# Seven half-size products in place of eight for the gated up projections of four SwiGLU layers, with the operand and result sums on VectorE

## The diff under test

In chunks 2 to 10 of the four SwiGLU blocks, a chunk (512 output channels by 1024) and `hT` (1024 by 256 tokens) are each cut into quarters, and the product is made of seven products of quarters, 56 matmuls of 128 columns. VectorE forms the four sums of weight quarters per chunk (`up_left_dve`), the four sums of `hT` quarters per block (`up_right_dve`), and the seven sums of results (`up_out_dve`); ScalarE copies the first product and later takes the SiLU in place. The conditioning slices are spread over up and down projections: seven in the up and seven in the down projection of blocks 0 and 1, six in block 2, instead of eleven, four, eleven, one and seven. A slice in an up projection is summed in two halves in two chunks. At the start, slices 0 and 2 are loaded and summed first, and chunks 0 and 1 are multiplied over the first half of the contraction (`first_halves_pe`) before slices 1 and 3 are needed. Semaphore counts shift accordingly.

```diff
+        def ada_sum_dve(dve, a, first=0, last=KT):
+
+            w, turn = ada_slot(a), ada_turn(a)
+            if first == 0:
+                if turn >= 2:
+                    dve.wait_ge(ada_reduced, turn - 1)
+                dve.wait_ge(ada_loaded[a if a < 4 else a % 2], 16 if a < 4 else 16 * (a // 2))
+                dve.tensor_scalar(ada_sum[:, turn % 2, :], w[:, 0, :], silu_c[:, 0:1], None, ALU.mult).then_inc(ada_step, 1)
+            for k in range(max(first, 1), last):
+                dve.wait_ge(ada_step, 8 * turn + k)
+                dve.scalar_tensor_tensor(out=ada_sum[:, turn % 2, :], in0=w[:, k, :], scalar=silu_c[:, k:k + 1], in1=ada_sum[:, turn % 2, :], op0=ALU.mult, op1=ALU.add).then_inc(ada_step, 1)
...
         def norm_dve(dve, gain, shift):
...
-            for a in range(4):
-                ada_sum_dve(dve, a)
-            for a in range(4):
-                ada_take_dve(dve, a, 4 + a)
-
-            dve.wait_ge(norm_pe_done, 2)
-            dve.wait_ge(ada_taken, 4)
-            dve.wait_ge(start_pool_done, 4)
-            for t in range(TT):
-                for k in range(0, 4):
-                    last = dve.tensor_scalar(hT[:, k, t * P:(t + 1) * P], psf[:, 1024 * t + k * P:1024 * t + (k + 1) * P], gain[:, k:k + 1], shift[:, k:k + 1], ALU.mult, ALU.add)
-            last.then_inc(norm_dve_done, 1)
-
-            dve.wait_ge(norm_act_done, 5)
-            dve.wait_ge(norm_dve_done, 7)
+            for half in range(2):
+                for a in (half, half + 2):
+                    ada_sum_dve(dve, a)
+                for a in (half, half + 2):
+                    ada_take_dve(dve, a, ada_bank(4 + a if half == 0 else a - 1))
+                if half == 0:
+                    dve.wait_ge(norm_pe_done, 2)
+                    dve.wait_ge(start_pool_done, 4)
+                dve.wait_ge(ada_taken, 2 * half + 2)
+                for k in range(4 * half, 4 * half + 4):
+                    last = dve.tensor_scalar(hT[:, k, 0:P], psf[:, k * P:(k + 1) * P], gain[:, k:k + 1], shift[:, k:k + 1], ALU.mult, ALU.add)
+                last.then_inc(norm_dve_done, 1)
+
+            dve.wait_ge(norm_act_done, 6)
+            dve.wait_ge(norm_dve_done, 8)
...
         def down_pe(pe, i, before, c0, nk, ada=(), kc0=None, ki=0, late=None, then=None, seven=None, taken=None):
...
                 for k in range(4):
+                    if ada and (j, k) in ((0, 2), (1, 0), (1, 2), (2, 2), (3, 0)):
+                        if (j, k) == (0, 2):
+                            pe.wait_ge(*then)
+                        a = ada[((0, 2), (1, 0), (1, 2), (2, 2), (3, 0)).index((j, k))]
...
+                    if ada and t == 0:
+                        a = ada[c - nc + 7]
+                        ada_reduce_pe(pe, a, ada_bank(6 + a % 2))
...
+        def up_block(j, at):
+
+            if at == 6 and j < 10:
+                return ps[:, 3, SEQ * (1 - j % 2):SEQ * (1 - j % 2) + SEQ]
+            return ps[:, 4 * (1 - j % 2) + at // 2, SEQ * (at % 2):SEQ * (at % 2) + SEQ]
...
+        def up_left_dve(dve, n, c0, j):
+
+            w = arrived(dve, c0 + j).rearrange("p (k c) -> p k c", k=KT)
+            a11, a12, a21, a22 = w[:, 0:4, 0:SEQ], w[:, 4:8, 0:SEQ], w[:, 0:4, SEQ:512], w[:, 4:8, SEQ:512]
+            s1, s2, s4 = (up_left_part(part) for part in range(3))
+
+            if j > 2:
+                dve.wait_ge(gated_products, up_products_count(n, j - 1, 2))
+            dve.tensor_tensor(s1, a21, a22, ALU.add).then_inc(gated_left, 1)
+            if j > 2:
+                dve.wait_ge(gated_products, up_products_count(n, j - 1, 3))
+            dve.wait_ge(gated_left, up_left_count(n, j, 1))
+            dve.tensor_tensor(s2, s1, a11, ALU.subtract).then_inc(gated_left, 1)
+            dve.tensor_tensor(a21, a11, a21, ALU.subtract).then_inc(gated_left, 1)
+            if j > 2:
+                dve.wait_ge(gated_products, up_products_count(n, j - 1, 4))
+            dve.wait_ge(gated_left, up_left_count(n, j, 2))
+            dve.tensor_tensor(s4, a12, s2, ALU.subtract).then_inc(gated_left, 1)
+
+        def up_right_dve(dve, n, i):
+
+            b11, b12, b21, b22 = hT[:, 0:4, 0:P], hT[:, 0:4, P:SEQ], hT[:, 4:8, 0:P], hT[:, 4:8, P:SEQ]
+            t1, t2, t3, t4 = (up_right_part(part) for part in range(4))
+
+            up_ready(dve, i)
+            dve.tensor_tensor(t1, b12, b11, ALU.subtract).then_inc(seven_tokens, 1)
+            dve.tensor_tensor(t3, b22, b12, ALU.subtract).then_inc(seven_tokens, 1)
+            dve.wait_ge(seven_tokens, up_right_count(n) + 1)
+            dve.tensor_tensor(t2, b22, t1, ALU.subtract).then_inc(seven_tokens, 1)
+            dve.wait_ge(seven_tokens, up_right_count(n) + 3)
+            dve.tensor_tensor(t4, b21, t2, ALU.subtract).then_inc(seven_tokens, 1)
+
+        def up_pe(pe, n, c0, j, ada, mem):
+
+            w = arrived(pe, c0 + j).rearrange("p (k c) -> p k c", k=KT)
+            s1, s2, s4 = (up_left_part(part) for part in range(3))
+            t1, t2, t3, t4 = (up_right_part(part) for part in range(4))
+
+            def product(place, left, right):
+                for m in range(2):
+                    for k in range(4):
+                        last = pe.matmul(up_block(j, place)[:, m * P:(m + 1) * P], left[:, k, m * P:(m + 1) * P], right[:, k, :], start=(k == 0), stop=(k == 3), skip_group_check=True)
+                return last
+
+            if j >= 4:
+                pe.wait_ge(gated_out, up_out_count(n, j - 2, 5))
+            elif j == 2:
+                pe.wait_ge(swiglu_dve_done, 11 * n + 1)
+            product(1, w[:, 4:8, 0:SEQ], hT[:, 4:8, 0:P])
+            product(0, w[:, 0:4, 0:SEQ], hT[:, 0:4, 0:P]).then_inc(gated_products, 1)
+            pe.wait_ge(seven_tokens, up_right_count(n) + 4)
+            pe.wait_ge(gated_left, up_left_count(n, j, 1))
+            product(2, s1, t1).then_inc(gated_products, 1)
+            pe.wait_ge(gated_left, up_left_count(n, j, 2))
+            product(3, s2, t2).then_inc(gated_products, 1)
+            if j == 2:
+                pe.wait_ge(swiglu_dve_done, 11 * n + 2)
+            pe.wait_ge(gated_left, up_left_count(n, j, 4))
+            product(5, s4, hT[:, 4:8, P:SEQ]).then_inc(gated_products, 1)
+            if j > 2:
+                pe.wait_ge(gated_out, up_out_count(n, j - 1, 4))
+            elif mem:
+                pe.wait_ge(mem_act_done, 4)
+                pe.wait_ge(mem_dve_done, 4)
+            for a in ada:
+                ada_reduce_pe(pe, a, up_ada_place(j), taken=0)
+            product(4, w[:, 4:8, SEQ:512], t4)
+            product(6, w[:, 0:4, SEQ:512], t3).then_inc(chunks_used, 1)
+
+        def up_out_dve(dve, n, c0, j):
+
+            p1, p2, p5, p6, p4, p3, p7 = (up_block(j, at).rearrange("p (m c) -> p m c", m=2) for at in range(7))
+            part, late = view(gdn_work, 0, 2, P), view(gdn_work, 256, 2, P)
+            gate, up = cbuf[:, j % 2, 0:2, 4:260], aT[:, 2 * j:2 * j + 2, :]
+
+            dve.wait_ge(chunks_used, c0 + j + 1)
+            dve.wait_ge(swiglu_act_done, up_act_count(n, j, 1))
+            dve.tensor_tensor(part, gate[:, :, 0:P], p6, ALU.add).then_inc(gated_out, 1)
+            dve.tensor_tensor(gate[:, :, 0:P], gate[:, :, 0:P], p2, ALU.add)
+            dve.wait_ge(gated_out, up_out_count(n, j, 1))
+            dve.tensor_tensor(late, part, p5, ALU.add).then_inc(gated_out, 1)
+            dve.wait_ge(gated_out, up_out_count(n, j, 2))
+            dve.tensor_tensor(gate[:, :, P:SEQ], late, p3, ALU.add).then_inc(gated_out, 1)
+            dve.tensor_tensor(part, part, p7, ALU.add).then_inc(gated_out, 1)
+            dve.wait_ge(gated_out, up_out_count(n, j, 4))
+            dve.tensor_tensor(up[:, :, P:SEQ], part, p5, ALU.add)
+            dve.tensor_tensor(up[:, :, 0:P], part, p4, ALU.add).then_inc(gated_out, 1)
...
+        def first_halves_pe(pe, c0, half):
+
+            pe.wait_ge(norm_act_done, 5 + half)
+            pe.wait_ge(norm_dve_done, 7 + 2 * half)
+            for j in range(2):
+                w = (ring[:, (c0 + j) % R, :] if half else arrived(pe, c0 + j)).rearrange("p (k c) -> p k c", k=KT)
+                for m in range(4):
+                    for k in range(4 * half, 4 * half + 4):
+                        last = pe.matmul(ps[:, 4 + 2 * j + m // 2, (m % 2) * SEQ:(m % 2 + 1) * SEQ],
+                                         w[:, k, m * P:(m + 1) * P], hT[:, k, :], start=(k == 0 and m % 2 == 0), stop=(k == KT - 1), skip_group_check=True)
+                if half:
+                    last.then_inc(chunks_used, 1)
+
         def swiglu_pe(pe, n, i, c0, ada=(), mem=False):
 
             if i is None:
-                pe.wait_ge(norm_dve_done, 8)
+                first_halves_pe(pe, c0, 0)
+                for a in (1, 3):
+                    ada_reduce_pe(pe, a, ada_bank(a - 1))
+                first_halves_pe(pe, c0, 1)
+            else:
+                first_channels_pe(pe, i, c0)
+            if mem:
+                mem_pe(pe)
```

(189 more changed lines are left out.)

82 lines of the change are left out of this document (45 added, 37 removed).

## The computation

```python
def swiglu(h, w1, w3, w2):
    return (jax.nn.silu(h @ w1) * (h @ w3)) @ w2
...
    for layer in range(DEPTH):                       # DEPTH = 2
        mod = silu_c @ w_ada[layer] + b_ada[layer]   # 1024 -> 9 * 1024
        sh1, sc1, g1, sh2, sc2, g2, sh3, sc3, g3 = [...]
        h = modulate(rmsnorm(x, norm_g[layer, 0]), sh1, sc1)
        x = x + 0.5 * g1 * swiglu(h, ffn_w1[layer, 0], ffn_w3[layer, 0], ffn_w2[layer, 0])
        ...                                          # attention
        h = modulate(rmsnorm(x, norm_g[layer, 2]), sh3, sc3)
        x = x + 0.5 * g3 * swiglu(h, ffn_w1[layer, 1], ffn_w3[layer, 1], ffn_w2[layer, 1])
```

## Where the time went without the edit

| what | value |
|---|---|
| time, median of three runs | 3716.34 us (3714.46 to 3726.11) |
| span of the profiled execution | 3717.0 us |
| TensorE matmuls (PE) busy | 3667.4 us, 99% of the span, x18452 |
| VectorE (DVE) busy | 1567.6 us, 42%, x2772 |
| ScalarE (ACT) busy | 736.1 us, 20% |
| mean granted TensorE clock | 0.998 |
| moved from memory, first three fortieths of the span | 398, 282, 199 GB/s |
| chain of waits, by engine | PE 98%; issue 1%; DVE 1%; ACT 1%; DMA 0% |

### Profiler output for the unedited kernel

The page is one execution under the profiler, slowest core; times in us unless marked ns, Lnnn a source line. Parts: engine busy times, 40 slices in busy tenths (PEclk is TensorE's granted clock), DMA queues, the critical chain, the costliest instruction groups (busy, mean ns, idle before and its releaser), DMA issues.

```text
span 3717.0 us, 42263 instructions
## 1 busy us (share of the span) xinstructions
PE 3667.4 (99%) x18452; PEld 2737.0 (74%) x18452; DVE 1567.6 (42%) x2772; ACT 736.1 (20%) x1434; POOL 15.9 (0%) x43
## 2 busy tenths in 40 slices
PE   6999999999999999999999999999999999999999
PEld 5856697785668687587957679778657977757795
DVE  5434342334420345223833236736523673432384
ACT  1003400100431044211112111133211113521110
POOL 1000000000000000000000000000000000000000
PEclk9999999999999999999999999999999999999999
DMA  9753476554324442343443334432333444334342
GB/s 398 282 199 136 172 293 242 226 196 167 127 104 159 167 150 108 119 159 125 171 159 132 119 114 168 173 140 110 114 115 113 168 173 159 114 113 159 123 178 102
DMA packets 42472, 598.74 MB, mean 161 GB/s; under 512 B 4736, under 2 KB 4752, under 8 KB 6192
## 3 DMA queue, kind: packets, MB, share of 16 engines
q1 hardware_dynamic: 41024, 589.94, 42.9%
q0 software_dynamic: 1264, 6.10, 0.4%
HBM read 594.97 MB, written 1.05 MB: 160 GB/s over the span
## 4 chain that ended last, share of the span: by engine, by line
PE 98%; issue 1%; DVE 1%; ACT 1%; DMA 0%
PE ps L600 25%; PE ps L2602 12%; PE ps L483 9%; PE ps L382 8%; PE ps L463 5%; PE ps L2060 4%; PE ps L503 3%; PE ps L2093 3%; PE ps L796 3%; PE ps L2502 3%; PE ps L1568 2%; PE ps L1588 2%; PE ps L2829 2%; PE ps L1563 2%; PE ps L813 1%; PE ps L625 1%
## 5 line engine op out<-in xcount | busy, mean ns | idle before, releaser
L600 PE MATMUL ps<-hT,ring 128*128 128x256 f32 (+1 forms) x5568 | 941.6, 331 | 3.6 <-DVE stat L324 3.6
L600 PEld LDWEIGHTS ps<-hT,ring 128*128 128x128 f32 x5568 | 855.1, 191 | 88.1 <-issue 7.7
L483 PE MATMUL ps<-ring,aT 128*128 128x512 f32 x784 | 341.1, 592 | 0.0
L483 PEld LDWEIGHTS ps<-ring,aT 128*128 128x128 f32 x784 | 147.9, 190 | 179.1 <-issue 178.9
L463 PE MATMUL ps<-ring,aT 128*128 128x512 f32 x448 | 196.1, 597 | 0.0
L1308 DVE TENSOR_TENSOR aT<-cbuf,ps 128x512 f32<-128x512 f32 x44 | 30.3, 688 | 374.7 <-ACT cbuf L1292 374.7
L223 DVE SCALAR_TENSOR_TENSOR memT<-big,silu_c,memT 128x512 f32<-128x512 f32 x238 | 179.0, 752 | 8.5
L2060 PE MATMUL ps<-hT,ring 128*128 128x256 f32 x768 | 174.5, 384 | 0.0
L525 ACT ACTIVATE big<-x 128x1024 f32<-128x1024 f32 x34 | 35.9, 1057 | 696.6 <-DVE x L577 389.9
L2060 PEld LDWEIGHTS ps<-hT,ring 128*128 128x128 f32 x768 | 146.8, 193 | 26.7 <-issue 7.7
L463 PEld LDWEIGHTS ps<-ring,aT 128*128 128x128 f32 x448 | 85.1, 191 | 103.6 <-issue 103.5
(11 more groups left out here) (546 smaller groups left out, 4634.9 us busy)
## 6 DMA issues: line engine op xcount, KB each, us to landing
ring<-weights_in SPq DMA_DIRECT2D x244, 2048.0 KB, 7.7
big<-ada_in SPq DMA_DIRECT2D x34, 2048.0 KB, 7.8
ring<-ada_in SPq DMA_DIRECT2D x2, 2048.0 KB, 22.7
big<-b_gate_in POOLq DMA_DIRECT2D x1, 1536.0 KB, 17.3
x<-x_in SPq DMA_DIRECT2D x1, 1024.0 KB, 4.8
big<-b_gate_in POOLq DMA_DIRECT2D x1, 1024.0 KB, 8.9
big<-mem_in POOLq DMA_DIRECT2D x1, 1024.0 KB, 5.5
out<-big SPq DMA_DIRECT2D x2, 512.0 KB, 2.6
```

The lines of the kernel that those rows point to most:

```text
L483: last = pe.matmul(ps[:, 2 * t + half, :], aT[:, 4 * c + k, t * P:(t + 1) * P], w[:, k, half * 512:(half + 1) * 512], start=first, stop=(4 ...
L600: last = pe.matmul(ps[:, bank + m // 2, (m % 2) * SEQ + at:(m % 2) * SEQ + at + n], w[:, k, m * P:(m + 1) * P], hT[:, k, at:at + n], start ...
```

## Forecast, written ahead of the run

The prediction took TensorE to bound the kernel where the change acts. From 3716 us it subtracted 47 us for the chunks and 8 us for the start, then added 2 us for short waits: 3663 us, range 3650 to 3690 us.

## On the chip

The edit saved 1.2% of the run time.

The changed kernel takes 3674.55 us (median of four runs, 3674.21 to 3674.70), against 3718.20 us for the kernel before (median of four, 3714.46 to 3726.11). The ratio is 0.9875, with a 95% interval of 0.9861 to 0.9889: faster by 1.25%, or 43.65 us. The forecast was 3663 us, with a range of 3650 to 3690 us.

What follows compares the result with a forecast made beforehand.

Steps and rivals of the forecast that it cites:

- The pace of a chunk: Up chunks of the SwiGLU blocks on TensorE: 1.30 us less in each of 36 chunks, 47 us in all.
- VectorE keeps up: VectorE in the new chunks: 11.5 us of work per chunk, below 12.5 us, so nothing shows on TensorE.
- the slower path that the forecast named: VectorE falls behind, leaving 2 us per chunk open on TensorE: about 3733 us; slower by over 0.3% had chance 0.05.
- Short waits, 2 us in all: Where blocks begin and end: short waits add 2 us to the forecast time.
- The start, 8 us: First two chunks: starting after two conditioning slices, near 28 us, both end near 61 instead of 70 us; 8 us saved.

## Looking back

### Why the prediction was nearly right: the chunk was sized well, the start and one order of work were not

**The main cause.** The kernel is 43.65 us faster (3674.55 against 3718.20 us) because TensorE, which bounds it, takes 12.51 us instead of 13.81 us for each of 36 up chunks, 46.8 us in all; the rest of the change gave 2.8 us at the start and lost 6.2 us in one chunk. With eight products put back and all else of the change kept, the time was 3718.98 us, level with the kernel before, and in its trace the first model took 40.7 us longer behind the start than in the changed kernel, which is 46.8 us less the 6.2 us that only the changed kernel loses.

**The pace of a chunk: right.** The forecast took the pitch from chunks elsewhere in the kernel that already used seven products, 12.51 us, and not from 7/8 of 13.81 us, which would be 12.08 us. The new chunks have exactly that pitch. Halving the columns does not halve an instruction: 13.81 us over 64 instructions is 215.8 ns, 12.51 us over 112 is 111.7 ns. The step from eight to seven products thus saves 9.4%, not 12.5%.

**VectorE keeps up: right.** The forecast gave it about 11.5 us of work per chunk where a conditioning slice is summed as well. In the second block (500 to 600 us) it was busy for 82.6 of 100 us and waited 1.2 to 2.7 us for TensorE ahead of each set of result sums. The 269 us of added VectorE work cost TensorE nothing in 35 of the 36 chunks: in the new products the trace shows one wait only, that for the memory copies below. So the slower path that the forecast named, a VectorE that leaves 2 us of each chunk open on TensorE (3733 us), did not show.

**Short waits, 2 us in all: too small, because of the order of work on VectorE.** The forecast left 2 us for waits where blocks begin and end. One chunk alone lost 6.2 us. In the fourth block, VectorE copies the transposed memory tokens out of PSUM, and TensorE waits for that ahead of the sixth product of chunk 2. By the code this wait stands earlier than it must: the seventh product writes PSUM bank 3, which ScalarE's copies read (done at 1087.7 us), while the banks that VectorE's copies read, 0 and 2, are written next by chunk 3. Had TensorE waited only there, chunk 3 would have begun near 1099.4 us, by estimate from products of 1.79 us, and the copies ended at 1099.05 us; no run tried this. The change put the copies behind the weight sums of the next chunk, which wait for products of the present one; VectorE, idle for 5.86 us, could have done the four copies, 1.4 us together, in that time. TensorE idled for 3.2 us, and then its clock was granted at half its level (0.50 of 2.4 GHz, that is 1.2 GHz) until about 1105 us, which cost some 3 us more. The Trainium skill, page "TensorE: Matmul & The Clock Gate", section "What's actually happening", says that the array's clock has these two states and that the lower one is the state without recent activity; the trace agrees, with 0.50 behind this wait and 1.00 in the chunks around it. With the copies moved ahead of the weight sums, the chunk took 12.51 us. With the wait kept but filled with extra matmuls, it took 15.97 us instead of 18.74 us, so the slow rows come from the idling and not from the products. What the clock costs is not fixed: with the old start put back, the same wait of 3.2 us was followed by one slow product and not two, and the chunk took 17.59 us. Moving the copies lowered the median by only 3.9 us (3670.64 us), since other parts of those runs were slower, 4.7 us in the one that was traced, 3.3 us of it where the clock fell at other places; the 6.2 us rest on the trace.

**The start, 8 us: mis-sized, 2.8 us.** The change multiplies the first two chunks over one half of the contraction before the other half is ready. The forecast had the first half start near 28 us, and it did (28.26 us). It had the second half start near 47 us and end near 61 us instead of 70 us, 9 us that it counted as 8; the second half started at 53.6 us and ended at 69.2 us. Two parts were left out or too small. Slice 1 had arrived only when its sum began, at 37.6 us instead of 35 us (the forecast's own division, 13 MB at 398 GB/s, gives 33 us). And between the end of the two sums (49.4 us) and the second half lie a reduction of 1.9 us, the taking of the sums and the scaling of `hT`, 4.2 us in all, none of which was counted. Besides, both kernels ran their first chunk-long stretch of matmuls slower than the 13.8 us assumed: 16.8 us in the kernel before (41.39 to 58.19), 16.4 and 15.6 us for the two halves here. For the second half the cause is the granted clock, 0.50 until about 57.1 us, which by estimate costs 1.8 us. For the other two the record of the clock in these traces begins only after they have started, so their cause is not shown; in the run with the filled gaps, whose record begins earlier, the first half started at 0.50 (28 to 30 us). The old end was 72.9 us, not 70 us, which gave back 2.9 us. With the old start put back alone, the kernel took 3676.79 us, 2.2 us more than the changed kernel.

**The sum.** 46.8 + 2.8 - 6.2 = 43.4 us by the traces, against 47 + 8 - 2 = 53 us forecast. Of the 11.6 us by which 3663 us was short, 5.2 us are the start, 4.2 us the slow chunk beyond the 2 us allowed, and 1.9 us the kernel before, whose median rose from 3716.34 to 3718.20 us with a fourth run; the rest is rounding. All three errors point the same way, so the total was not saved by luck.

### What to carry to other kernels

Price a smaller tile by the pitch of the same tile measured in the same kernel, not by the ratio of the arithmetic. When new work goes onto an engine's queue, look for whatever another engine waits for that now stands behind it: here four copies, 1.4 us together, queued behind sums that waited for TensorE, cost 6.2 us. An idle gap on the bounding engine can cost more than its length when its clock falls behind it: 3.2 us of waiting cost 6.2 us in one trace and 5.1 us in another, so a short wait in a dense stretch is worth removing.

### What the runs showed of the hardware that was not expected

A float32 matmul instruction of 128 columns took 111.7 ns back to back against 215.8 ns for 256 columns, 3.8 ns more than half. After 3.2 us in which TensorE only waited, the granted clock was 0.50 for about 6 us of dense work (1099.2 to 1105 us), and some 3 us were lost. With the old start put back, the same wait was followed by one slow product (3.65 us) and one at full speed (1.95 us), and some 1.9 us were lost. With 14 extra matmuls in that wait the two following products ran near full speed or at it (2.02 and 1.95 us instead of 3.76 and 3.04 us).
